# A hybrid decoder layer on eight cores: attention keys signalled per head, unread matmuls at the turn of head 6, and a new layout of casts, fills and jobs

## What was changed

The keys' semaphores `a_k` and `a_k_other` now count heads, not pairs: each is raised behind either head's writes, and `logits(h)` waits for `h + 1`. The overwrite of a head's places waits for the logits of the head that read them last (`2 * j - 1 + e`), not for both. ScalarE's `ka` job waits for both heads on both semaphores. `warm` may stand ahead of the turn of heads 2, 4 and 6 and then writes the upper half of `px[1]` without a wait; WARM asks for four such matmuls at head 6, and those at head 7 (`exp` and `pt`) are gone. All of LO_DVE, HI_DVE, LAG, WARM, FILL, TOPK_AT and the order of the list are new; in the list `gate (0, 1)` now stands before `aturn 2`, and `ka 2` behind `attend 2` and `aturn 0`. The same matmuls of the projections and the same bytes are done.

```diff
@@ the settings @@
...
-WARM = {("aturn", 3): 4, ("bra", 3): 3, ("exp", 7): 3, ("mturn", 0): 3, ("pt", 7): 3, ("rows", 0): 3, ("rows", 3): 8,
-        ("rows", 7): 1, ("rows", 9): 4, ("turned", 1): 1, ("turned", 2): 2, ("turned", 4): 10, ("turned", 7): 2,
-        ("turned", 8): 3, ("turned", 9): 5, ("wo", 0): 4, ("wo", 1): 2}
+WARM = {("aturn", 3): 4, ("bra", 3): 3, ("exp", 6): 4, ("mturn", 0): 5, ("rows", 0): 3, ("rows", 2): 9,
+        ("rows", 3): 10, ("rows", 4): 2, ("rows", 8): 3, ("turned", 0): 10, ("turned", 2): 2, ("turned", 3): 6,
+        ("turned", 9): 9, ("wo", 0): 4, ("wo", 1): 2}
...
@@ the order of the steps, its last part @@
-        ("kother", 0), ("attend", -1), ("job", "ka", 1), ("attend", 0), ("job", "gate", (1, 0)), ("kmean", 1),
-        ("kother", 1), ("attend", 1), ("job", "br", (1, 0)), ("job", "ka", 2), ("attend", 2), ("aturn", 0),
-        ("kmean", 2), ("kother", 2), ("attend", 3), ("job", "gate", (1, 1)), ("job", "br", (1, 1)), ("job", "ka", 3),
-        ("attend", 4), ("aturn", 1), ("kmean", 3), ("job", "gate", (0, 0)), ("kother", 3), ("attend", 5),
-        ("attend", 6), ("aturn", 2), ("job", "gate", (0, 1)), ("attend", 7), ("aturn", 3), ("job", "bra", 0),
-        ("mturn", 0), ("mturn", 1), ("job", "wo", 0), ("job", "wo", 1),
+        ("job", "ka", 0), ("kmean", 0), ("kother", 0), ("attend", -1), ("job", "ka", 1), ("attend", 0),
+        ("job", "gate", (1, 0)), ("kmean", 1), ("kother", 1), ("attend", 1), ("job", "br", (1, 0)), ("attend", 2),
+        ("aturn", 0), ("job", "ka", 2), ("kmean", 2), ("kother", 2), ("attend", 3), ("job", "gate", (1, 1)),
+        ("job", "br", (1, 1)), ("job", "ka", 3), ("attend", 4), ("aturn", 1), ("kmean", 3), ("job", "gate", (0, 0)),
+        ("kother", 3), ("attend", 5), ("attend", 6), ("job", "gate", (0, 1)), ("aturn", 2), ("attend", 7),
+        ("aturn", 3), ("job", "bra", 0), ("mturn", 0), ("mturn", 1), ("job", "wo", 0), ("job", "wo", 1),
...
@@ -793,7 +791,8 @@
                 elif kind == "ka":
 
                     if n:
-                        act.wait_ge(sem("a_k"), n)
+                        act.wait_ge(sem("a_k"), 2 * n)
+                        act.wait_ge(sem("a_k_other"), 2 * n)
                     act.activation(ta[1][:], ps, ACT.Square).then_inc(sem("a_square"), 1)
                     act.activation(ta[0][:], ps, ACT.Copy).then_inc(done, 1)
                 elif kind == "gate":
@@ -884,13 +883,11 @@
                 elif step[0] == "kother":
 
                     act.wait_ge(sem("a_kn"), step[1] + 1)
-                    if step[1]:
-
-                        act.wait_ge(sem("a_logits"), 2 * step[1])
                     for e in range(2):
+                        if step[1]:
+                            act.wait_ge(sem("a_logits"), 2 * step[1] - 1 + e)
                         p, other = (slice(64 * i, 64 * i + 64) for i in (e, 1 - e))
-                        last = act.activation(k_twice[other, e, :], ta[0][p, :], ACT.Copy)
-                    last.then_inc(sem("a_k_other"), 1)
+                        act.activation(k_twice[other, e, :], ta[0][p, :], ACT.Copy).then_inc(sem("a_k_other"), 1)
                 elif step[0] == "attend":
                     h = step[1]
                     if h >= 0:
@@ -1235,15 +1232,13 @@
                     dve.scalar_tensor_tensor(out=ta[0][:], in0=ta[0][:], scalar=g_ka, in1=ta[1][:], op0=ALU.mult,
                                              op1=ALU.mult).then_inc(sem("a_kn"), 1)
                     dve.wait_ge(sem("a_kn"), j + 1)
-                    if j:
-
-                        dve.wait_ge(sem("a_logits"), 2 * j)
                     for e in range(2):
+                        if j:
+                            dve.wait_ge(sem("a_logits"), 2 * j - 1 + e)
                         p = slice(64 * e, 64 * e + 64)
                         link(dve.tensor_copy(k_twice[p, e, :], ta[0][p, :]))
-                        last = dve.tensor_tensor(k_low[0:64, e, :], ta[0][p, :], k_twice[p, e, :].bitcast(F32),
-                                                 ALU.subtract)
-                    last.then_inc(sem("a_k"), 1)
+                        dve.tensor_tensor(k_low[0:64, e, :], ta[0][p, :], k_twice[p, e, :].bitcast(F32),
+                                          ALU.subtract).then_inc(sem("a_k"), 1)
                 elif step[0] == "attend":
                     h = step[1]
                     if h + 1 < A_HEADS:
@@ -1499,10 +1494,14 @@
             def warm(at):
 
                 n = WARM.get(at, 0)
-                if n:
+                bank = px[0][:, 0:HALF]
+                if at[0] == "exp" and at[1] < A_HEADS - 1:
+                    assert at[1] in (2, 4, 6) or not n
+                    bank = px[1][:, HALF:S]
+                elif n:
                     pe.wait_ge(sem("a_out"), A_HEADS - 1)
                 for _ in range(n):
-                    pe.matmul(px[0][:, 0:HALF], reset[:, 0:P], reset[:, 0:HALF], start=True, stop=True)
+                    pe.matmul(bank, reset[:, 0:P], reset[:, 0:HALF], start=True, stop=True)
 
             def after_aturns():
 
@@ -1511,8 +1510,8 @@
 
             def logits(h):
                 pe.wait_ge(sem("a_q"), 1)
-                pe.wait_ge(sem("a_k"), h // 2 + 1)
-                pe.wait_ge(sem("a_k_other"), h // 2 + 1)
+                pe.wait_ge(sem("a_k"), h + 1)
+                pe.wait_ge(sem("a_k_other"), h + 1)
                 if h >= 2:
                     pe.wait_ge(sem("a_out"), h - 1)
                 if h % 2 == 0:
```

More of the change, by code:

```diff
@@ L62 @@
 BANKS = 4
-LO_DVE = {0, 2, 3, 7, 9, 10, 11, 12, 13, 14, 15, 16, 20, 22, 24, 26, 27, 28, 29, 30, 31, 32, 33, 34, 35, 37, 38, 40,
-          41, 50, 52, 60, 61, 63, 64, 66, 67, 68, 70, 72, 74, 75, 76, 78, 79, 82, 83, 84, 85, 86, 87, 92, 93, 94, 95,
-          96}
-HI_DVE = {0, 1, 7, 11, 15, 16, 17, 20, 21, 26, 27, 29, 30, 31, 40, 41, 44, 45, 49, 53, 55, 61, 62, 63, 64, 66, 68, 69,
-          71, 72, 74, 77, 78, 82, 88, 89, 95, 96}
+LO_DVE = {1, 2, 3, 4, 7, 8, 9, 10, 11, 13, 15, 16, 17, 19, 20, 21, 24, 25, 28, 29, 30, 31, 33, 35, 41, 42, 45, 46, 47,
+          52, 53, 59, 62, 66, 67, 68, 69, 70, 71, 72, 74, 75, 76, 77, 78, 79, 81, 82, 83, 84, 85, 86, 87, 92, 93, 95,
+          96}
+HI_DVE = {0, 1, 4, 7, 8, 15, 16, 17, 18, 24, 27, 28, 29, 32, 35, 42, 48, 49, 57, 67, 68, 73, 75, 77, 82, 88, 89, 93,
+          94}
 LAG = {"br": 2, "fb": 2, "ka": 3, ("br", (1, 0)): 3, ("br", (1, 1)): 3, ("br", (2, 0)): 7, ("br", (2, 1)): -40,
-       ("bra", 0): 0, ("fb", 0): 5, ("fb", 1): -34, ("fb", 2): -12, ("fb", 3): 0, ("gate", (0, 0)): 0,
-       ("gate", (0, 1)): 5, ("gate", (1, 0)): 1, ("gate", (1, 1)): -40, ("gate", (2, 0)): 1, ("gate", (2, 1)): -6,
[9 rows of a table removed]
+       ("bra", 0): 5, ("fb", 0): 6, ("fb", 1): -39, ("fb", 2): -3, ("fb", 3): 0, ("gate", (0, 0)): 2,
+       ("gate", (0, 1)): 5, ("gate", (1, 0)): 2, ("gate", (1, 1)): -32, ("gate", (2, 0)): 1, ("gate", (2, 1)): -17,
[9 rows of a table added]
 ROWS = [OWN] + [NT + m for m in range(NTM)] + list(range(OWN))
@@ L95 @@
 TWO_BANKS = {"ki", "fb", "ka"}
-WARM = {("aturn", 3): 4, ("bra", 3): 3, ("exp", 7): 3, ("mturn", 0): 3, ("pt", 7): 3, ("rows", 0): 3, ("rows", 3): 8,
-        ("rows", 7): 1, ("rows", 9): 4, ("turned", 1): 1, ("turned", 2): 2, ("turned", 4): 10, ("turned", 7): 2,
-        ("turned", 8): 3, ("turned", 9): 5, ("wo", 0): 4, ("wo", 1): 2}
[L103 to L125, removed]
[8 rows of a table removed]
-           ("job", "za", 0): 1.5, ("job", "zc", 0): 0.5, ("kmean", 0): 3, ("kmean", 1): 2, ("kmean", 3): 4,
-           ("kother", 0): 4, ("kother", 1): 2, ("kother", 2): 4, ("kother", 3): 1, ("kturn", 1): 0.5, ("kturn", 2): 3,
@@ new lines @@
+WARM = {("aturn", 3): 4, ("bra", 3): 3, ("exp", 6): 4, ("mturn", 0): 5, ("rows", 0): 3, ("rows", 2): 9,
+        ("rows", 3): 10, ("rows", 4): 2, ("rows", 8): 3, ("turned", 0): 10, ("turned", 2): 2, ("turned", 3): 6,
+        ("turned", 9): 9, ("wo", 0): 4, ("wo", 1): 2}
+FILL = {"aturn": 4, "bo": 3, "bturn": 8, "clog": 8, "cpt": 12, "cpv": 2, "cturn": 6, "exp": 10, "index": 7, "kmean": 3,
+        "kturn": 4, "level": 10, "mturn": 1, "pt": 2, "qaturn": 11, "qbturn": 9, "rows": 5, "state": 0, "turnq": 6,
+        ("aturn", 0): 0, ("aturn", 1): 0, ("aturn", 2): 48, ("aturn", 3): 4, ("bturn", 1): 1, ("bturn", 2): 7,
+        ("exp", -1): 17, ("exp", 0): 41, ("exp", 1): 9, ("exp", 2): 0, ("exp", 3): 18, ("exp", 4): 0, ("exp", 5): 13,
+        ("exp", 6): 21, ("exp", 7): 0, ("index", 0): 5, ("index", 1): 0, ("index", 2): 2, ("index", 3): 10,
+        ("index", 4): 6, ("index", 5): 0, ("index", 6): 2, ("index", 7): 26, ("kmean", 0): 3, ("kmean", 1): 0,
+        ("kmean", 2): 7, ("kmean", 3): 6, ("kturn", 0): 1, ("kturn", 1): 2, ("kturn", 2): 15, ("kturn", 3): 0,
+        ("level", -1): 25, ("level", 0): 37, ("level", 1): 45, ("level", 2): 46, ("level", 3): 26, ("level", 4): 12,
+        ("level", 5): 16, ("level", 6): 24, ("mturn", 0): 30, ("mturn", 1): 4, ("pt", -1): 46, ("pt", 0): 28,
```

(53 more changed lines are left out.)

## The computation

```python
h = rms_norm(x, norm_in)
proj = h @ w_in          # split: qa ka va za | qi ki wi | qb fb ib gb | qc zc | gates
qa = rms_norm(qa.reshape(B, S, 8, 64), q_norm_a)
ka = rms_norm(ka.reshape(B, S, 8, 64), k_norm_a)
# A: the indexer picks 256 keys of each query, then attention with ALiBi
score = einsum(relu(qi . ki), wi) * IDX_SCALE      # causal
_, idx = lax.top_k(score, 256)
logits = q . k[idx] * 64 ** -0.5 - slope * dist
oa = softmax(logits) . v[idx] * silu(za)
# B: gated linear recurrence, 4 heads; C: attention to 256 memory tokens, 4 heads
ob = rms_norm(hgrn2(silu(qb), fb, ib, lb), o_norm_b) * silu(gb)
oc = memory_attention(qc, kc, vc) * silu(zc)
ys = einsum('bsnc,ncd->bsnd', [oa, ob, oc], w_branch)
out = x + (sigmoid(gates) * ys).sum(branches) @ w_out
```

## Baseline

| | us |
|---|---|
| median of 3 runs | 454.58 |
| the runs | 454.06 to 456.3 |
| the profiled execution | 454.14 |
| its slowest core, span | 452.4 |
| spans of the eight cores | 443.2 to 452.4 |

### One profiled run, no edit

One profiled execution on the slowest core, in us unless ns is written; L12 is line 12 of the kernel. 1 busy time (PEld: TensorE's weight loads), 2 busy tenths in 40 slices (PEclk: granted clock), 3 DMA queues, 4 the chain that ended last, 5 costly groups with the idle time before them and its releaser, 6 DMA issues.

```text
span 452.4 us, 6165 instructions; the slowest of 8 cores (443.2 to 452.4 us)
## 1 busy us (share of the span) xinstructions
PE 430.9 (95%) x2412; PEld 362.5 (80%) x2417; DVE 338.6 (75%) x402; ACT 224.3 (50%) x293; POOL 147.8 (33%) x116
## 2 busy tenths in 40 slices
PE   7879999999999999999999999999999998996997
PEld 2647778887888899999999999987867877776765
DVE  3988799572695989998959899797538675685165
ACT  2887763432878666221356213326275625885230
POOL 2362006570011316330584289532022221207100
PEclk9999999989999999999999999999989999996699
DMA  7987791521071160003714550561351180693101
GB/s 218 314 263 241 200 260 45 156 75 48 9 225 46 45 189 2 2 1 97 273 52 138 185 177 12 179 194 48 107 172 48 48 278 0 191 321 139 48 0 46
DMA packets 16782, 57.59 MB, mean 127 GB/s; under 512 B 1905, under 2 KB 1905, under 8 KB 16753
## 3 DMA queue, kind: packets, MB, share of 16 engines
q1 hardware_dynamic: 16754, 57.21, 40.1%
HBM read 56.67 MB, written 0.52 MB: 126 GB/s over the span
## 4 chain that ended last, share of the span: by engine, by line
PE 79%; DMA 8%; ACT 6%; DVE 5%; issue 1%; SPq 1%; ACTq 0%
PE pj L1279 20%; PE pj L1281 20%; PE pj L1280 20%; DMA raw<-in_w 5%; PE px L1670 4%; DMA h_raw<-in_w 3%; PE px L1428 2%; PE pj L1444 2%; PE px L1495 2%; PE px L1437 2%; PE px L1625 1%; PE px L1650 1%; DVE k_low L1244 1%; PE px L1521 1%; PE px L1479 1%
## 5 line engine op out<-in xcount | busy, mean ns | idle before, releaser
L596 POOL TENSOR_TENSOR w_lo<-raw,w_hi 128x1024 fp32r<-128x1024 f32 x41 | 103.1, 2528 | 182.4 <-DVE w_hi L965 116.7
L1279 PE MATMUL pj<-w_hi,h_hi 128*128 128x256 f32 (+1 forms) x358 | 114.7, 320 | 2.2 <-DVE h_lo L948 1.5
L1281 PE MATMUL pj<-w_hi,h_lo 128*128 128x256 f32 (+1 forms) x358 | 112.3, 314 | 0.0
L1280 PE MATMUL pj<-w_lo,h_hi 128*128 128x256 f32 (+1 forms) x358 | 112.2, 313 | 0.0
L971 DVE TENSOR_TENSOR w_lo<-raw,w_hi 128x1024 fp32r<-128x1024 f32 x50 | 70.4, 1429 | 11.0 <-ACT w_hi L704 10.2
L1279 PEld LDWEIGHTS pj<-w_hi,h_hi 128*128 128x128 f32 x358 | 68.2, 191 | 8.2 <-issue 2.9
L704 ACT ACTIVATE w_hi<-raw 128x1024 fp32r<-128x1024 f32 x55 | 56.1, 1054 | 35.4 <-DMA raw<-in_w 32.7
L1281 PEld LDWEIGHTS pj<-w_hi,h_lo 128*128 128x128 f32 x358 | 68.2, 190 | 4.1
L1280 PEld LDWEIGHTS pj<-w_lo,h_hi 128*128 128x128 f32 x358 | 68.3, 191 | 4.0 <-issue 0.2
L1279 PE MATMUL pj<-h_hi,w_hi 128*128 128x512 f32 x144 | 58.2, 404 | 0.0
L1281 PE MATMUL pj<-h_hi,w_lo 128*128 128x512 f32 x144 | 56.8, 394 | 0.0
(11 more groups left out here) (264 smaller groups left out, 715.5 us busy)
## 6 DMA issues: line engine op xcount, KB each, us to landing
raw<-in_w SPq DMA_DIRECT2D x91, 512.0 KB, 5.9
xt<-in_x SPq DMA_DIRECT2D x8, 512.0 KB, 5.4
h_raw<-in_w SPq DMA_DIRECT2D x6, 512.0 KB, 8.5
xt<-in_mem SPq DMA_DIRECT2D x2, 512.0 KB, 9.9
xo<-in_x SPq DMA_DIRECT2D x1, 512.0 KB, 3.4
out<-xo SPq DMA_DIRECT2D x2, 256.0 KB, 2.0
params<-in_params SPq DMA_DIRECT2D x1, 42.5 KB, 11.2
gains<-in_gains SPq DMA_DIRECT2D x1, 8.0 KB
```

The costliest lines, as they stand in the source:

```text
L596: pool.tensor_tensor(lo_of(c), raw_of(c), hi_of(c).bitcast(F32), ALU.subtract).then_inc(sem("w_lo_pool"), 1)
L1279: pe.matmul(o, a_hi, b_hi, start=first, stop=False)
L1280: pe.matmul(o, a_hi, b_lo, start=False, stop=False)
L1281: return pe.matmul(o, a_lo, b_hi, start=False, stop=last)
```

## Forecast, written ahead of the run

It took TensorE, late in the attention, to go at the pace of one head's chain. Signals -1.5, clock -2, dropped unread matmuls +0.5 and layout 0 gave -3 us in the mean; it predicted 452.0 us, range 446.5 to 458.5.

## On the chip

The edit saved 3.0% of the run time.

The changed kernel takes 442.0 us in the median against 455.9 us for the kernel before: a ratio of 0.9699, 95% interval 0.9655 to 0.9742. The ratio is of its three executions at 440.7 to 442.0 us; in two more, of 458.3 and 459.8 us, two cores of one die had a mean clock of 0.93. In the profiled executions the slowest core goes from 452.4 to 438.9 us, the mean of the eight cores from 449.1 to 437.7 us, and the spread of the cores from 443.2..452.4 to 436.6..438.9 us.

A forecast was written before the change was run, and what follows sets the result against it.

The forecast's parts named there:

- The term of the signals: Last heads of the attention: keys signalled head by head shorten TensorE's two waits for keys; counted as 1.5 us gained.
- The bound of 2.9 us: TensorE's two waits for keys: logits of head 6 about 1.3 us earlier, the 1.6 us wait gone; 2.9 us at most.
- The term of the clock: Behind head 6's logits: full clock back early, value groups 3.2 us, logits and turns about 3; one chance in three, mean 2.
- a gap of 2.2 us: TensorE's idle time before the logits of head 6, expected to remain at 2.2 us instead of 3.5 us.
- The new layout, counted as 0: New layout of casts, fills and job order: nothing definite priced, 0 on average with a spread of 3 us.
- The sign of the dropped unread matmuls: Head 7: dropping the unread matmuls was to take back some 0.5 us of the gain.
- The way to the other side: New order starves a full stretch, or early idle time drops the clock, costing about 6 us; time would be 459 us.
- likeliest case of -2.5 us: Whole kernel: the change called likeliest, -2.5 us, beside a mean of -3 us.

## Review

### Why the prediction was wrong

**What the time was made of.** The main cause of the 14 us is that TensorE no longer stands still in the last heads of the attention, and so no longer loses its clock there. In the kernel before, its slowest core waited 3.53 us for the keys of heads 6 and 7 and then ran at half clock (0.50) from about 411 to past 425 us; sixteen value matmuls took 3.51 us. In the changed kernel none of the eight cores waits for keys there, the clock is 1.00 over the same stretch and the same matmuls take 1.89 to 2.00 us. Between the turns (transposes) of heads 5 and 7 the mean core needs 9.8 us instead of 16.5; another 4.3 us were gained between the start of the attention and the turn of head 5, 2.2 us of them between the turns of heads 3 and 4, where cores 0 and 5 of the kernel before had waited 2.4 and 2.0 us for keys and lost the clock, too. The first 325 us did not move, though most of the edited entries act there.

What a lost clock costs can be estimated within one execution of the kernel before, between cores that compute the same: core 2 has a mean granted clock of 0.974 and a span of 452.4 us, core 1, at full clock all through the attention, 0.996 and 445.9 us.

```profile
core 1: 445.9 us, clock 0.996
core 2: 452.4 us, clock 0.974
...
core 4: 443.2 us, clock 0.992
core 5: 452.4 us, clock 0.974
```

From the first logits on core 2 needs 8.2 us more (127.2 against 119.0). Its wait for the keys of head 6 was 3.53 us, that of core 1 1.43 us; the rest, some 6 us, is an estimate of what the clock took.

The time is that of the slowest core, and the four slowest cores are the four with the lowest mean clock (0.974 to 0.977). In the changed kernel all eight keep the clock there, and lie within 2.3 us of each other instead of 9.2 us. The Trainium skill, "TensorE: Matmul & The Clock Gate", section "HAM oscillation — how this bites in real kernels", describes the pattern: a wait long enough to re-throttle the array makes the work behind it start cold. This case's trace agrees, with 0.50 granted behind a wait of 3.53 us and 1.00 where the wait is gone; here the clock also fell behind much shorter waits (last section). By the section "Terms" of the same page a throttled stretch costs about its length times the share of the clock withheld, which as an estimate from the two mean clocks is 0.022 of 452 us, 10 us; the two spans differ by 6.5 us and the stretches from the first logits by 8.2 us, the longer wait included, so the measured price is lower.

**The term of the signals was taken too small.** The prediction gave 1.5 us, of at most 2.9 us, to keys signalled head by head. Measured, the signals alone took 3.1 us off the kernel before (ratio 0.9931, 0.9897 to 0.9964), and on top of the new layout 5.9 us off the slowest core (446.3 to 440.4). The bound of 2.9 us was read from the two waits in one core's trace. Another core of the same execution, core 0, waited 2.38 and 4.16 us for the same keys. With the new layout and signals per pair TensorE waited three times and 5.7 us for those keys. A wait in one core's trace before prices a change only for that core, and as long as nothing else moves.

**The term of the clock was right in kind.** The prediction named the half clock behind head 6 as the larger stake, about 6 us, and gave it one chance in three. It did come back in full. But not by the way it named: it was to come from the signals and the four unread matmuls, with a gap of 2.2 us left. The signals alone didn't bring it. With them the logits of head 6 still waited 2.76 us in core 0, now for ScalarE's copy of the keys, which stood behind two casts of weights (to 407.30, while VectorE was done at 406.80), and the clock was 0.58 from 410 to 415; the turn of head 6 ran at half clock in all six cores that can be compared. The prediction took 408.84 us as the time of ScalarE's copy for head 6. That copy had begun at 407.78 only because of the two casts in front of it, and the prediction didn't ask what ScalarE did before. With the four casts of that step (two of them ScalarE's) moved behind the copies the way from turn 5 to turn 6 went from 7.1 to 5.1 us, at full clock.

**The new layout, counted as 0, is half of the gain.** Alone it took the slowest core from 452.4 to 446.3 us. The prediction said that nothing in its rows priced it. That holds for the first 325 us, where it did nothing; in the last heads the trace of the kernel before shows three pieces. One is the place of those two casts. One is the unread matmuls at head 7, the next point. The third is a wait for weights: ahead of the keys of heads 6 and 7 ScalarE makes the high parts of four chunks, and in the kernel before it waited there for their transfers. Core 2, 385 to 412 us:

```profile
ACT h_hi L704 <- DMA h_raw<-in_w: 2.4, 3, 1.2
```

The cores of that execution differ in this wait, and the wait of TensorE for the keys of head 6 goes with it: 3.1 us and 4.2 us in core 0, 2.4 and 3.5 us in core 2, 2.0 and 2.9 us in core 6, none and 0.8 us in core 4. With the new layout ScalarE waited at most 0.5 us there, in all 32 cores of the four kernels that have it; from 380 to 400 us the transfers ran at 267 GB/s (core 4) where they had run at 175 GB/s (core 2). In the four kernels with the old layout the wait came in some cores each time, up to 4.2 us. So by this comparison some 2.4 of the 3.53 us that the prediction meant to shorten by signals were late transfers. Which entries of the layout brought the transfers forward was not tried.

**The sign of the dropped unread matmuls was wrong.** The prediction had their loss at head 7 cost 0.5 us. They were a wait, not a help. The trace of the kernel before, core 2, where the second line is these matmuls:

```profile
422.77 0.42 PE L1428 MATMUL px<-ident,oa 128*128 128x128 f32 x1
424.22 1.06 PE L1505 MATMUL px<-reset 128*128 128x512 bf16 x2 [1.03 <-DVE oa L1257]
425.08 1.80 PE L1428 MATMUL px<-ident,pr 128*128 128x128 f32 x8
```

They wait for the division of head 6, since they write into a bank that it reads, and the turn behind them waits with them. With the signals and the later casts but the old unread matmuls the way from turn 6 to turn 7 took 7.2 us, 4.9 us with the changed ones; every kernel without those at head 7 needs 4.8 or 4.9 us. That run also had the four new ones at head 6, but taking these out of the changed kernel left the way at 4.9 us. The four at head 6 are not shown to be worth anything: 1.5 us on the slowest core of one execution, 0.5 us in the mean, and in the timed runs 0.9719 of the kernel before without them, 0.9699 with them, with intervals that overlap.

**The way to the other side** that the prediction named, a stretch starved by the new order, didn't come: the longest wait of TensorE in the changed kernel, 2.7 us at the start, stands in the kernel before as well, and nothing else adds up to over 1.7 us.

**The sum.** Its likeliest case of -2.5 us doesn't follow from its terms. Without the return of the clock, two chances in three, they give -1.5 + 0.5 = -1 us; -3 us is the mean. The 459 us of its other side lies outside its own range. Neither is why it missed: with the signals at their bound and the clock returned in full, its terms reach about -9 us, and the rest of the 14 us is what it put at nothing or gave the wrong sign.

**What stays open.** The kernel before with the signals, the four later casts and the changed unread matmuls has a mean span of 440.6 us over the six of its cores that stayed off 0.81 of the clock, the changed kernel 437.7 us over eight. Of the 2.9 us between them 0.9 us lies between the turns of heads 5 and 6, most of it from one core, whose ScalarE waited 4.2 us for transfers ahead of the keys and whose TensorE then waited 2.42 us and lost the clock. 2.0 us lie ahead of the turn of head 5, most of them between the turns of heads 0 and 1 (14.8 us there, 13.1 us in the changed kernel). They belong to other entries of the layout (the place of the projection of keys for heads 4 and 5, other casts, fills); which, was not tried.

### What to carry to other kernels

Where an engine runs from wait to wait at the end of a chain, look in every core for the granted clock behind each wait: one wait of 3.5 us had some 15 us of half speed behind it, and the four slowest cores were the four with the lowest mean clock. Before pricing an earlier signal, list all the producers it stands for and what each did just before: a signal per half pays in full only once the last of them isn't queued behind unrelated work, or behind work that waits for a transfer. A filler instruction that waits for something its successor doesn't need is a wait; check its semaphore and its bank before counting it as warmth.

### What the runs showed of the hardware

A turn at half clock stood behind a wait of 1.39 us (1.92 us, core 6 of the kernel with the signals and the later casts), and one behind a wait of 0.87 us (1.97 us, core 4 of the changed kernel without the four unread matmuls). But the other seven cores of that same execution had a wait of 0.85 to 0.89 us at the same place, with the same matmuls before it, and their turns took 1.09 us; and a wait of 1.56 us in the changed kernel with signals per pair had matmuls at full speed behind it. The length of the wait in front of the drop doesn't decide it; what does, these runs don't show.

Beside the two levels of 1.2 and 2.4 GHz (0.50 and 1.00) a third one, 0.81, was granted. Windows of core 2 in the kernel before with the signals alone, all engines (window, busy of TensorE, its weight loads, VectorE, ScalarE, GpSimd, then clock, DMA share, GB/s):

```profile
400.00:410.00 10.00, 9.48 (x45) 7.83 (x44) 8.46 (x10) 8.99 (x10) 2.10 (x1) 0.81 0.92 311
430.00:448.00 18.00, 14.94 (x58) 11.49 (x58) 9.92 (x11) 3.55 (x5) 0.00 (x0) 0.81 0.07 29
```

The turn of eight takes 1.22 us there instead of 1.03. The Trainium skill, "TensorE: Matmul & The Clock Gate", section "Seeing it yourself", describes this level as a peak-current limit of 13/16 of the clock that takes the whole die. Here it was held by cores 2 and 3 while cores 0 and 1 of the same die were at 0.985 in the mean, with stretches at full and at half clock only; so in this trace it did not take the whole die but a pair of cores.
